# Last stage of a hybrid decoder step: pair sums of odd token tiles on GpSimd, expert-row loads released by landings

**Trace summary.** How to read it: one execution, slowest core, us unless ns; L and a number is a source line. 1 busy time by engine, 2 the same in 40 slices (tenths; PEclk the granted TensorE clock), 3 DMA queues, 4 the chain that set the end, 5 groups by cost and what they waited for, 6 DMA issues and landing times.

```text
span 1260.6 us, 16204 instructions
## 1 busy us (share of the span) xinstructions
PE 1060.3 (84%) x5599; PEld 669.8 (53%) x5600; DVE 511.9 (41%) x1043; ACT 287.6 (23%) x576; POOL 190.7 (15%) x327
## 2 busy tenths in 40 slices
PE   4799999999997899788877999356999997999920
PEld 0465878899994566555536887232333333333300
DVE  1644343233327877543344544651122221222147
ACT  1423121101105565432432221001111110111112
POOL 1212000100001222103320110001121211212123
PEclk8799999999998999988988999558999998999965
DMA  9988101111102103069845010925749999997156
GB/s 333 306 312 302 53 6 45 38 34 51 50 1 72 50 20 105 1 233 340 272 151 191 35 51 34 379 82 191 281 181 377 390 383 422 363 398 293 47 178 242
DMA packets 69700, 229.85 MB, mean 182 GB/s; under 512 B 12360, under 2 KB 25032, under 8 KB 54266
## 3 DMA queue, kind: packets, MB, share of 16 engines
q1 hardware_dynamic: 53130, 185.35, 39.1%
q0 software_dynamic: 16496, 43.49, 10.1%
HBM read 212.50 MB, written 27.32 MB: 190 GB/s over the span
## 4 chain that ended last, share of the span: by engine, by line
PE 72%; DMA 8%; DVE 7%; issue 6%; ACT 4%; SPq 2%; POOL 1%; POOLq 0%; ACTq 0%; DVEq 0%
PE psum L927 15%; PE psum L567 7%; PE psum L911 7%; DMA wada<-in_w_ada_dram 4%; PE psum L687 4%; PE psum L623 4%; PE psum L688 4%; PE psum L689 4%; PE psum L625 4%; PE psum L624 4%; PE psum L708 3%; PE psum L895 2%; PE psum L762 2%; PE psum L717 2%; ACT pexp L1063 2%
## 5 line engine op out<-in xcount | busy, mean ns | idle before, releaser
L927 PE MATMUL psum<-wgu,xT 128*64 128x512 f32 x864 | 201.2, 620 | 15.7 <-issue 7.5
L927 PEld LDWEIGHTS psum<-wgu,xT 128*64 128x64 f32 x864 | 63.1, 142 | 133.9 <-issue 131.3
L911 PE MATMUL psum<-wdn,hidT 128*64 128x512 f32 x216 | 98.2, 597 | 6.1 <-issue 6.1
L1657 DVE SCALAR_TENSOR_TENSOR gated<-th,psum 128x256 f32<-128x256 f32 x27 | 11.4, 421 | 217.1 <-ACT th L1193 217.1
L912 PE MATMUL psum<-wdn,hidT 128*64 128x512 f32 x216 | 98.4, 598 | 0.0
L687 PE MATMUL psum<-hTH,wcvH 128*128 128x352 f32 x288 | 93.9, 326 | 2.1 <-DVE wcvL L1274 2.1
L688 PE MATMUL psum<-hTH,wcvL 128*128 128x352 f32 x288 | 93.0, 323 | 0.0
L689 PE MATMUL psum<-hTL,wcvH 128*128 128x352 f32 x288 | 92.9, 323 | 0.0
L623 PE MATMUL psum<-wH,hTH 128*128 128x512 f32 (+1 forms) x216 | 88.6, 410 | 3.1 <-DVE hTL L1263 3.1
L708 PE MATMUL psum<-kT,qz 128*128 128x512 f32 (+3 forms) x192 | 77.6, 518 | 14.8 <-ACT pexp L1063 13.2
L625 PE MATMUL psum<-wH,hTL 128*128 128x512 f32 (+1 forms) x216 | 86.0, 398 | 0.0
(11 more groups left out here) (295 smaller groups left out, 1799.4 us busy)
## 6 DMA issues: line engine op xcount, KB each, us to landing
wgu<-in_w_gate_dram SPq DMA_DIRECT2D x32, 1024.0 KB, 10.4
wgu<-in_w_up_dram SPq DMA_DIRECT2D x32, 1024.0 KB, 12.9
wdn<-in_w_down_dram SPq DMA_DIRECT2D x32, 1024.0 KB, 12.0
wada<-in_w_ada_dram SPq DMA_DIRECT2D x24, 1024.0 KB, 7.5
kseq<-in_cache_k_dram SPq DMA_DIRECT2D x64, 256.0 KB, 3.7
vseq<-in_cache_v_dram POOLq DMA_DIRECT2D x64, 256.0 KB, 3.4
yg<-y_scratch SPq DMA_DIRECT2D x16, 512.0 KB, 6.3
wcv<-in_w_in_dram SPq DMA_DIRECT2D x12, 512.0 KB, 3.9
```

The lines of the kernel that those rows point to most:

```text
L911: mm(psum[0:LW, 5 + n, :], hidT[:, c, 0:LW], wdn[sa][:, c, a], start=(c == 0), stop=(c == FC - 1))
L927: last = mm(psum[lo:lo + LW, 2, :].rearrange("p (g n) -> p g n", g=2), xT[:, c, lo:lo + LW], wgu[s][:, :, c, :], start=(c == 0), stop=(c = ...
```

**Timings so far.**

| | value |
|---|---|
| time, median of 3 runs | 1274.79 us (1270.36 to 1277.36) |
| the profiled execution's own time | 1262.29 us |
| its span | 1260.6 us |
| start of the last stage's loads to the end of the span | 1212.2 to 1260.6 us |
| VectorE busy from 1212 to 1261 us | 33.88 us |
| ScalarE, GpSimd busy in the same stretch | 10.34 us, 15.55 us |
| what the DMA engines moved from 1217 to 1222 us | 404 GB/s |

**Computes.**

```python
e_val, e_idx = lax.top_k(in_grp, TOP_K_EXP)              # two experts per token
...
x = x + g_f * _hier_moe(h2, w_rg, b_rg, w_re, b_re, w_gate, w_up, w_down)
...
y_prompt = _rmsnorm(xp, ln_final)                        # (1, 1024, 1024)
y_sample = _rmsnorm(xs, ln_final)                        # (8, 4, 1024)
```

**Patch.** GpSimd adds the two expert rows of tiles 1, 3, 5 and 7. It adds those of tile 1 before it makes any root, and those of tile t+3 before the root of tile t, for t = 0, 2, 4. VectorE waits for these sums and only adds them to `x1`. SyncE issues the load of pair t+3 when pair t has landed, and from pair 6 on also when the buffers' earlier tile has been added; before, it waited for the sum of pair t. The place of the load in SyncE's program, between the stores of tiles t-1 and t, stays.

```diff
@@ SyncE
             for t in range(NT):
                 if t + 3 < NT:
-                    sp.wait_ge(W["comb_done"], 2 * t + 1)
+                    sp.wait_ge(W[f"yg_in{t % 3}"], 32 * (t // 3 + 1))
+                    if t + 3 >= NYG:
+                        sp.wait_ge(W["comb_done"], t + 4 - NYG)
                     load_pair(t + 3)
                 sp.wait_ge(W["fin_done"], t + 1)
@@ ScalarE
-                act.wait_ge(W["comb_done"], 2 * t + 2)
+                act.wait_ge(W["comb_done"], t + 1)
@@ VectorE
             for t in range(NT):
                 n = rows(t)
-                dve.wait_ge(W[f"yg_in{t % 3}"], 32 * (t // 3 + 1))
                 y0, y1 = yg[t % NYG][0][0:n, :], yg[t % NYG][1][0:n, :]
-                TT(y0, y0, y1, ALU.add).then_inc(S["comb_done"], 1)
-                dve.wait_ge(W["comb_done"], 2 * t + 1)
+                if t % 2:
+                    dve.wait_ge(W["pool_sum"], t // 2 + 1)
+                else:
+                    dve.wait_ge(W[f"yg_in{t % 3}"], 32 * (t // 3 + 1))
+                    link(TT(y0, y0, y1, ALU.add))
                 if t == NT - 1:
                     link(TT(y0, y0, gate_fs[0:n, :], ALU.mult))
                 TT(x1[0:n, t, :], x1[0:n, t, :], y0, ALU.add).then_inc(S["comb_done"], 1)
@@ GpSimd
+            def pool_sum(t):
+                n = rows(t)
+                pool.wait_ge(W[f"yg_in{t % 3}"], 32 * (t // 3 + 1))
+                y0, y1 = yg[t % NYG][0][0:n, :], yg[t % NYG][1][0:n, :]
+                nc.gpsimd.tensor_tensor(y0, y0, y1, ALU.add).then_inc(S["pool_sum"], 1)
+
+            pool_sum(1)
             for t in range(NT):
                 n = rows(t)
+                if t % 2 == 0 and t + 3 < NT:
+                    pool_sum(t + 3)
                 pool.wait_ge(W["ssq3_done"], t + 1)
                 inverse_root(rs2[0:n, t:t + 1], ss2[0:n, t:t + 1], D, NORM_EPS, S["rstd3_done"])
```

More of the change, by code:

```diff
@@ L316, in build @@
         xgT_ps xT_sb gu_ps th_done hid_done hidT_ps hidT_sb y_ps y_done y_out
-        yg_in0 yg_in1 yg_in2 comb_done gmul_done ssq3_done rstd3_done fin_done fin_out0 fin_out1
+        yg_in0 yg_in1 yg_in2 comb_done gmul_done pool_sum ssq3_done rstd3_done fin_done fin_out0 fin_out1
         dve_step pool_step m_dve_step""".split()
```

**After the run.** Run time went up by 1.5%.

The change made the kernel slower: 1289.62 us, median of 4 runs (1285.27 to 1289.79), against 1273.66 us before (4 runs, 1270.36 to 1277.36). The ratio is 1.0149 with a 95% interval of 1.0114 to 1.0184, or +15 to +23 us. The two medians lie 16.0 us apart, and the forecast of 1287 us (1279 to 1295) held.

The account below looks back on a forecast made before the run. The last stage was taken as bound by VectorE, about 3.85 us a tile. First scaling +3, two loop turns +12 to +13, the rest about -2.5: +13 us, 1274.8 to 1288; predicted 1287 us, range 1279 to 1295.

Parts of the forecast that it names:

- closed loop: Last stage: scaling t-1, load of pair t+3, its landing, GpSimd's sum, root t, scaling t; two tiles take about 14 us, not 7.7.
- the landing: Last stage, loads of pairs: each lands 5 us after its issue, before GpSimd's sum and the root.
- The release of the loads by landings: SyncE in the last stage: moves only pair 3, earlier by about 1.3 us.
- The sum of the prediction: Last stage, all terms together: +13 us, so 1274.8 us becomes 1288 us.
- The first scaling: VectorE, tile 0 of the last stage: starts at 1226 instead of 1223.3 after pair 3's sum and the root, +3 us.
- The two turns of the loop: Up to scalings 2 and 4: two tiles take about 14 us instead of 7.7, twice, +12 to +13 us.
- The sum on GpSimd: Last stage, GpSimd adding one pair's rows: about 2 us, estimated from a copy of 512 columns in 0.71 us.
- The end: Rest of the last stage after the loop: runs at VectorE's pace with two additions fewer, about -2.5 us.
- The way to the other side: Last stage: pairs 5 and 7 summed before their roots are due, saving 4.9 and 1.8 us, 1268 us; faster given 4%.

**Why the prediction was right, and which terms were mis-sized.**

Stage times below run from VectorE's first sum of two rows to the start of its last scaling, and each is read from one profiled execution; kernel times are medians.

- **The main cause is a closed loop through the program order of two engines.** GpSimd added pair t+3 before it made the root of tile t, and SyncE loaded pair t+3 only behind the store of tile t-1. So scaling t waited for a load that scaling t-1 had released. VectorE stood idle for 4.8, 9.1 and 8.8 us ahead of the scalings of tiles 0, 2 and 4. Two tiles then took 15.1 and 14.8 us instead of 7.7 and 7.5, and the last stage grew from 36.6 to 54.5 us. Either link undone removes most of it: with the sums moved behind the roots the stage took 41.5 us and the kernel 1275.1 us; with the loads issued ahead of the stores and the sums left in place, 41.8 us and 1272.4 us, beside 1271.8 us for the kernel before in the same comparison.
- **The wait for the landing is the larger part, the slow sum the smaller.** With all sums on VectorE and GpSimd only waiting for the landings, the stage took 49.2 us, 12.6 of the 18.0 us. The remaining 5.4 us came with the sums on GpSimd, of 2.34 us each. In the chain of waits one turn is the load's 6.0 us, the sum's 2.3 us, a root, and VectorE's work between.
- **The release of the loads by landings hardly matters**, as forecast, since all but one of them stand behind a store anyhow: alone it gave 1272.7 us against 1271.8 us (ratio 1.0008, 0.9976 to 1.0040), and 38.1 us in the stage.
- **The sum of the prediction came out at +13 us for the stage, and it measured +18.0.** The term that was mis-sized is the landing, put at 5 us. That is what the stage's first load takes, with nothing ahead of it (4.9 us in the trace before); the two blocks of pair 3 took 5.5 and 6.6 us in that same trace, and the later ones up to 8.2. The first scaling was put at +3 us, with pair 3 landing some 5 us after VectorE's first sum; it landed 7.5 us after it, with the pairs before it still in flight, and the term measured +5.4. The two turns of the loop were put at about 14 us each, +12 to +13 together; the landings took 6.0 and 5.7 us, a turn nearly 15 us, and they measured +14.7. The sum on GpSimd (about 2 us foreseen, 2.34 measured) added another third of a microsecond to each.
- **The end came out right for a reason that is partly another.** It was put at -2.5, for two additions fewer on VectorE, and measured -2.2. But behind scaling 4 VectorE has only one addition fewer, that of tile 7, 1.2 us. The rest is waits for landings, 1.6 us there in the kernel before, which the slower loop had removed, less 0.7 us of a new wait for root 6. With all sums on VectorE and GpSimd only waiting, this step was already 1.2 us shorter.
- **The hit on the time is in part luck.** The loss was 16.0 us by the medians and 15 to 23 us by the interval, so +13 was too little. It was added to 1274.8 us, the median of the three runs then known; 31 later runs of the same kernel have a median of 1271.8 us. A start 3.0 us too high made up for much of the missing 5 us, and 1289.6 us lies within 1279 to 1295. The direction and the loop are no luck: the experiments show them.
- **The way to the other side did not come about**: it needed pairs 5 and 7 landed and summed before their roots were due, for 1268 us. When the loads were issued early enough for that, the kernel took 1272.4 us, no faster than before (ratio 1.0018, 0.9985 to 1.0050). Two things took the 4.9 us back: the first root still waited for pair 3 (the first scaling came 5.5 us later than before, from the first sum), and two scalings that met a sum of GpSimd took 3.37 us instead of 1.28, 4.2 us more in all. That second part stood in the trace before for whoever looked: GpSimd's one-column power, the second step of a root, took 1.41 to 1.53 us beside VectorE's additions and 0.54 to 0.55 us with VectorE idle. The prediction did not price it. Two of these in the kernel before, the first beside an addition, the second with VectorE idle:

```profile
1229.47 1.53 POOL L1710 TENSOR_TENSOR small<-small,cst 128x1 f32<-128x1 f32 x1
...
1240.12 0.55 POOL L1710 TENSOR_TENSOR small<-small,cst 128x1 f32<-128x1 f32 x1
```

The Trainium skill, SBUF — State Buffer, section "Who interferes with whom", says that a VectorE instruction with two inputs in SBUF contends with a GpSimd instruction that reads SBUF, and that one then blocks the other fully. The traces agree, for a scaling of VectorE (two tensors in SBUF and a column) and a sum of GpSimd: 3.38 us for a scaling of 1.28 us is the scaling and 2.1 us of a 2.34 us sum. In the changed kernel itself no sum of GpSimd met VectorE (all four took 2.34 us, with VectorE idle), so this blocking of a scaling by a sum is no part of the measured loss, only of what is left when the loop is opened.

The Trainium skill, GPSIMD Engine Reference, section "Elementwise — side-by-side cycle accounting", gives 4497 ns on GpSimd and 2293 ns on VectorE for a float32 addition of 2048 columns. By that, half the columns would take about 2.25 and 1.15 us (estimates); the trace has 2.34 and 1.22 us, so it agrees within 7%.

**What to carry to other kernels.**

Before work goes to an idle engine, ask what stands behind it in that engine's program: a short operation on the critical path (here a root of 0.75 us) must not stand behind a wait for data that it does not need, least of all data whose load is itself released by the result of that operation. Draw the loop over all queues, the DMA issuing engine too, and compare its period with the pace that it must keep (15 us against 7.7). Take the time of a landing from loads with as much in flight ahead of them as in the new order, not from the first load of a stage (here 6 to 7 us, not 5). And count work moved from VectorE to GpSimd as saved only where the two do not work at the same time on tensors in SBUF: here a sum on one and a scaling on the other ran one after the other.

**What the runs showed of the hardware that was not expected.**

- A float32 sum of two SBUF tiles on GpSimd and a two-tensor operation on VectorE did not overlap: with the sums moved behind the roots, a scaling of VectorE took 3.38 us instead of 1.28 and the sum 3.09 us instead of 2.34. The records count the time held as busy, so VectorE's busy share hides it.
- The hold goes both ways. In the changed kernel the first one-column step of a root took 0.18 to 0.19 us with VectorE idle and 1.28 to 1.29 us beside a scaling of VectorE. The first step of root 0, ahead of a scaling, and that of root 1, beside the scaling that began at 1238.08 us:

```profile
1237.20 0.18 POOL L1712 TENSOR_SCALAR small<-small 128x1 f32<-128x1 f32 x1
...
1238.12 1.29 POOL L1712 TENSOR_SCALAR small<-small 128x1 f32<-128x1 f32 x1
```

- The chain of waits of the changed kernel has 7.2 us for pair 3 (1 MB), which went out with two pairs still in flight (1227.5 to 1234.7 us), and 6.0 and 5.7 us for pairs 5 and 7, each with one other pair and a store just ahead. The shortest time to landing in the stage, 3.3 us, belongs to the last pair, of 32 rows, and is no measure of what a loop will pay.
